# Hybrid attention trunk on eight cores: the place of the band outputs' split, the buffer of the odd sparse heads' probabilities, and the banks of the last transposes

### What does this kernel compute?

```python
proj = x @ w_in + b_in        # x: 1024 x 2048
qa, ka, va, ga, qb, kb, vb, gb, qi, ki, wi = split(proj)
ya = chunk_relpos_attention(qa, ka, va, rel_bias)      # group A: 8 band heads, dim 128
yb = indexed_sparse_attention(rope(qb), rope(kb), vb,  # group B: 8 sparse heads, one common
                              rope(qi), rope(ki), wi, topk=256)   # key/value head
y = concat([ya * silu(ga), yb * silu(gb)]) @ w_out
ple = sigmoid(x @ w_pg + b_pg) * (p_i @ w_ple)
return layer_norm(ALPHA * x + y + ple, ln_g, ln_b)
```

### What was edited?

The two late banks change places: the second bank of the turns is 2, that of the odd sparse heads' value products 3. The turns alternate from `kb_turn 0` on (after V7's fourth step of eight) and not from V7's own turns. `kb_turn 1` comes two steps later, QB0's turn one step earlier. The split of the band outputs moves from the first step of GB1 to the first step of PG3. The first sparse head's `scale` and second `turn` come one step earlier. Odd sparse heads' probabilities go to `kb`, so head 9's exp waits for `kb_turn 1` and no longer for the split of `y`, and the load of `ln_g`, into `kb` and `vb`, waits for the last head's second turn and the split of `v` and no longer for both splits.

```diff
-LATE_RING, PV_BANK_2, TURN_BANK_2 = 2, 2, 3
+LATE_RING, PV_BANK_2, TURN_BANK_2 = 2, 3, 2
...
-stages.append((start["V7"] + 5 if b == "QB0" else end[b] + (7 if b == "QB1" else 4), ("block_turn", b)))
+stages.append((start["V7"] + 4 if b == "QB0" else end[b] + (7 if b == "QB1" else 4), ("block_turn", b)))
...
-stages += [(v7 + 3, ("kb_turn", 0)), (v7 + 4, ("kb_turn", 1)), (e + 1, ("b_split", "v")), (e + 9, ("b_split", "y"))]
+stages += [(v7 + 3, ("kb_turn", 0)), (v7 + 6, ("kb_turn", 1)), (e + 1, ("b_split", "v")), (start["PG3"], ("b_split", "y"))]
 for i in range(H_B):
     at = e + 3 + B_PERIOD[0] * i // B_PERIOD[1]
     sooner = 1 if i == H_B - 1 else 0
-    stages += [(at + n - sooner * (what in ("y_hi", "y_lo")), (what, H_A + i)) for what, n in B_STAGES.items()]
-    stages += [(at + n, ("turn", H_A + i, r)) for r, n in enumerate(B_TURNS)]
+    stages += [(at + n - sooner * (what in ("y_hi", "y_lo")) - (i == 0 and what == "scale"), (what, H_A + i)) for what, n in B_STAGES.items()]
+    stages += [(at + n - (i == 0 and r), ("turn", H_A + i, r)) for r, n in enumerate(B_TURNS)]
...
-FIRST_LATE_TURN = TURNS.index(("v_turn", H_A - 1, 0))
+FIRST_LATE_TURN = TURNS.index(("kb_turn", 0))
...
 def prob_of(head):
-    return y_f if head >= H_A and head % 2 else prob
+    return kb if head >= H_A and head % 2 else prob
...
 if b == "OB0" and s == (2, 0):
-    pool.wait_ge(b_lo, len(b_parts))
+    pool.wait_ge(b_lo, b_parts.index("v") + 1)
+    pool.wait_ge(turned, turn_no("turn", H_A + H_B - 1, 1) + 1)
     pool.dma_start(ln_g, io["ln_g"].partition_broadcast(P)).then_inc(ln_in, 16)
...
 elif h == H_A + 1:
-    act.wait_ge(b_lo, b_parts.index("y") + 1)
+    act.wait_ge(turned, turn_no("kb_turn", 1) + 1)
```

### What does the profiler show before the change?

The page is one execution under the profiler, slowest core; times in us unless marked ns, Lnnn a source line. Parts: engine busy times, 40 slices in busy tenths (PEclk is TensorE's granted clock), DMA queues, the critical chain, the costliest instruction groups (busy, mean ns, idle before and its releaser), DMA issues.

```text
span 582.2 us, 8642 instructions; the slowest of 8 cores (575.0 to 582.2 us)
## 1 busy us (share of the span) xinstructions
PE 559.0 (96%) x3340; PEld 513.7 (88%) x3340; DVE 430.3 (74%) x649; ACT 276.6 (48%) x394; POOL 109.2 (19%) x80
## 2 busy tenths in 40 slices
PE   6999999999999999999999999999897999999993
PEld 5999999778999989989989989989886788888882
DVE  3677673995435787686688677776479789999997
ACT  4554422685532262262253262262257577686680
POOL 2000620005323016015016025028004100100000
PEclk9899999999999999999999999999999799999997
DMA  8767783999123147256268267164069998999811
GB/s 224 246 185 228 236 170 107 274 326 274 65 74 100 37 159 245 94 163 225 73 176 247 75 178 244 40 209 144 36 202 321 295 362 265 262 328 343 310 60 72
DMA packets 32584, 111.74 MB, mean 192 GB/s; under 512 B 3888, under 2 KB 6336, under 8 KB 32160
## 3 DMA queue, kind: packets, MB, share of 16 engines
q1 hardware_dynamic: 30240, 102.32, 55.8%
q0 software_dynamic: 2304, 8.88, 5.6%
HBM read 110.13 MB, written 1.05 MB: 191 GB/s over the span
## 4 chain that ended last, share of the span: by engine, by line
PE 87%; DVE 6%; DMA 3%; issue 2%; ACT 1%; SPq 0%; DVEq 0%; ACTq 0%
PE banks L661 78%; PE banks L775 3%; PE banks L856 3%; DMA x_home<-in_w_slabs 1%; DVE slab_lo L1023 1%; DMA raw<-in_x_t 1%; PE banks L857 1%; PE banks L820 1%; PE banks L821 1%; DVE row L1325 0%; DVE row L1315 0%; ACT slab_hi L876 0%; DVE score L1211 0%; DVE gate_rows L543 0%; DVE banks L1145 0%
## 5 line engine op out<-in xcount | busy, mean ns | idle before, releaser
L876 ACT CAST slab_hi<-raw 128x1024 fp32r<-128x1024 f32 (+2 forms) x135 | 127.4, 957 | 77.0 <-PE banks L661 56.7
L1023 DVE TENSOR_TENSOR slab_lo<-raw,slab_hi 128x1024 fp32r<-128x1024 f32 (+2 forms) x107 | 113.3, 1074 | 24.7 <-ACT slab_hi L876 15.7
L661 PE MATMUL banks<-slab_hi,x_hi 128*128 128x512 f32 (+3 forms) x330 | 125.7, 381 | 1.1 <-DVE slab_lo L1023 1.1
L661 PE MATMUL banks<-slab_hi,x_lo 128*128 128x512 f32 (+3 forms) x330 | 122.5, 371 | 0.0
L661 PE MATMUL banks<-slab_lo,x_hi 128*128 128x512 f32 (+3 forms) x330 | 122.1, 370 | 0.0
L661 PE MATMUL banks<-x_hi,slab_hi 128*128 128x384 f32 (+1 forms) x512 | 120.7, 312 | 0.1
L661 PE MATMUL banks<-x_hi,slab_lo 128*128 128x384 f32 (+1 forms) x512 | 119.2, 309 | 0.0
L661 PE MATMUL banks<-x_lo,slab_hi 128*128 128x384 f32 (+1 forms) x512 | 119.2, 309 | 0.0
L625 POOL TENSOR_TENSOR slab_lo<-raw,slab_hi 128x1024 fp32r<-128x1024 f32 x28 | 67.8, 2439 | 249.0 <-ACT slab_hi L876 249.0
L661 PEld LDWEIGHTS banks<-x_hi,slab_hi 128*128 128x128 f32 x512 | 79.9, 188 | 0.9 <-issue 0.4
L661 PEld LDWEIGHTS banks<-x_hi,slab_lo 128*128 128x128 f32 x512 | 79.3, 188 | 0.0
(11 more groups left out here) (198 smaller groups left out, 720.6 us busy)
## 6 DMA issues: line engine op xcount, KB each, us to landing
raw<-in_w_slabs SPq DMA_DIRECT2D x119, 512.0 KB, 5.6
x_home<-in_w_slabs SPq DMA_DIRECT2D x40, 512.0 KB, 8.8
row<-in_w_slabs SPq DMA_DIRECT2D x13, 512.0 KB, 5.6
raw<-in_x_t SPq DMA_DIRECT2D x11, 512.0 KB, 4.7
bias_row<-in_b_rows POOLq DMA_DIRECT2D x13, 256.0 KB, 6.8
row<-in_x_t SPq DMA_DIRECT2D x4, 512.0 KB, 5.5
raw<-in_w_first SPq DMA_DIRECT2D x12, 164.0 KB, 4.3
toeplitz<-in_toep POOLq DMA_DIRECT2D x8, 128.0 KB, 4.9
```

The source lines that it names most:

```text
L661: last = nc.tensor.matmul(o, ll if p == 2 else lh, rl if p == 1 else rh, start=first and p == 0 and opens, stop=final and p == 2 and closes)
L876: last = nc.scalar.copy(h, raw_of(n)[:, at])
L1023: last = nc.vector.tensor_tensor(l, raw_of(n)[:, at], f(h), ALU.subtract)
```

### How long did it take before?

| | before |
|---|---|
| median of 3 runs | 584.96 us (583.72 to 588.07) |
| profiled execution's own time | 584.28 us |
| its span, slowest core (core 5) | 582.2 us |
| spans of the 8 cores | 580.2, 575.0, 577.8, 580.3, 575.5, 582.2, 581.5, 575.7 us |
| mean granted TensorE clock of core 5 | 0.982 of full |
| busy share: TensorE / VectorE / ScalarE / GpSimd | 96% / 74% / 48% / 19% |
| chain that ended last | PE 87%, DVE 6%, DMA 3%, issue 2% |

### What was expected?

TensorE was taken to set the time where the change acts; 1.5 + 4.3 + 2.8 = 8.6 us on the slowest core, cut to 7.4 us, gave 584.96 - 7.4 = 577.6 us, range 574 to 582.

### Faster or slower?

Change in run time: -0.52%.

| | before | changed |
|---|---|---|
| median | 585.41 us (14 runs) | 582.78 us (14 runs) |
| ratio | | 0.9948, 95% interval 0.9929 to 0.9967 |
| profiled execution's own time | 584.28 us | 581.89 us |
| spans of the cores | 575.0 to 582.2 us | 573.3 to 580.0 us |

The change makes the kernel faster by 2.6 us at the medians, 3.0 us by the ratio. Forecast were 7.4 us, with 574 to 582 us. A later series of the same kernel gave 581.53 us and 0.9958 (0.9936 to 0.9979), beside 585.16 us for the kernel before. Ratios, and the means over executions further down, leave out the executions in which the cores of a die had a clearly lower granted clock and took longer (593.60 and 597.97 us among the 14 of the changed kernel).

The account below looks back on a forecast made before the run.

Parts of the forecast that it names:

- a wait among V7's transposes: In V7 TensorE waits for a transposed tile's low half; two banks and wider-spaced turns were to remove 1.5 us.
- a wait ahead of head 8's value products: At the first sparse head TensorE waits on VectorE's queue; moving the split and reordering were to remove all 4.3 us.
- TensorE's clock after it: Behind the first sparse head's wait the clock is 0.57 over 8 us; removing the wait was to return 2.8 us.
- other cores and what might come back: Cores with smaller waits gain less and some wait returns elsewhere, so 8.6 us was cut to 7.4 us.
- the part for head 8: At the first sparse head, the moved split and earlier scale and turn were to save 4.3 us of wait, 2.8 of clock.
- its reader is nine steps off: In PG3 the split's 1.77 us lands on a VectorE nine tenths busy, but its reader OA0 is some nine steps off.
- the place and the releaser of both waits: TensorE waits 1.5 us in V7, transposes sharing one bank, and 4.3 us before the first sparse head's products, on VectorE.
- the order on VectorE as a cause of the one at head 8: Split (1.77 us), next head's "least" (1.22 us) and slab (1.28 us) stand ahead of the awaited subtraction, together 4.3 us.
- late loads of the layer norm's rows cost nothing: The rows of layer norm's gain are loaded later, still ahead of their use; no cost was set against this.

Follow-up runs that it names:

- a variant with the split in PG3: Changed kernel with GB1's bias row fetched ahead of GpSimd's rotary, run on the chip whose clock dips: 591.13 us, ratio 0.9939.
- the second trace of the changed kernel: The changed kernel run once more, unedited, on a chip without clock dips, beside the kernel before: 581.53 us, ratio 0.9958.
- the three variants that were to be told apart: Changed kernel with GB1's bias row fetched first, head 9's scale and second turn one step earlier, or both: 591.13, 591.10, 591.41 us on the dipping chip.

### Why was the prediction wrong?

The prediction took 7.4 us off: 1.5 us for a wait among V7's transposes, 4.3 us for a wait ahead of head 8's value products, 2.8 us for TensorE's clock after it, less 1.2 us for other cores and what might come back. Measured were 2.6 to 3.6 us at the medians of two series.

**Main cause: the wait moved one head on.** Head 8's wait did go (0.46 us was left on one core of one trace, nothing to speak of elsewhere), and its stage, from head 7's value products to head 8's, became 3.84 us shorter (17.02 to 13.18 us, mean of eight cores). But TensorE then arrived at head 9's value products earlier and waited there for the same kind of half (the low half of the turned probabilities, made on VectorE), 2.25 us as a mean and up to 3.54 us; in the kernel before no core waited at that place. That head 8's wait had given VectorE the time there is argued from the order of the work. The failing step is "some of the wait should come back elsewhere, so I take 7.4 us": the chain behind head 8 wasn't followed at TensorE's new speed. VectorE's queue ahead of head 9 hung on the bias row of the block GB1, which GpSimd fetched behind 7.4 us of rotary (on one core the row released VectorE 10.6 us after the fetch was issued): VectorE idled 1.0 to 2.9 us for it on five of the eight cores. The kernel before already shows how near that was: the change brought the eviction that adds the row 7.2 us forward on one core, and the fetch only 4.8 us. With the fetch put ahead of the rotary, and nothing else, the kernel took 579.59 us and the mean wait fell to 0.79 us (ratio 0.9874 to 586.45 us for the kernel before, against the change's 0.9958 to 585.16 us). The rest of the wait is the order on VectorE: with head 9's scale and second turn one step earlier as well no wait ahead of head 9's products was left, at 578.94 us, ratio 0.9907; that is 6.2 us less than the kernel before.

**Most of the clock's cost was not given back.** The 2.8 us rested on a clock of 0.57 over 8 us behind head 8's wait. That fall went with the wait and came again behind head 9's: 0.66 over 8.8 us on core 5. The stage from head 9 to 10 took 13.88 us and not 12.49. It goes with the wait: the five cores with 2.6 us of waiting or more took 14.10 to 15.62 us for it, the three with 0.7 to 1.7 us 12.5 us; with the bias row first, though, one core took 14.12 us after a wait of only 1.66 us. As an estimate from the stage means, the fall cost 2.2 us behind head 8 before (the stage from head 8 to 9 took 15.21 us, against 13.06 us now if its wait is taken off) and costs 1.4 us behind head 9 now, so some 0.8 us came back and not 2.8.

**V7 was overrated by a quarter, and still carries most of the result.** For the wait among V7's transposes 1.5 us were forecast, 1.11 us came (21.01 to 19.90 us): the second bank lets the transposes run ahead to V7's own, which wait 0.58 us for the eviction of V. This part alone, on the kernel before, gave 583.65 us and 0.9967, and 2.1 of the 2.8 us that the whole change took off the mean span of the cores (579.3 us before, 577.2 us with this part, 576.5 us with all). So the part for head 8, from which 7.1 of the 8.6 us were expected, added some 0.7 us; in single traces even that doesn't show (from V7 to the end 154.28 us with it, 154.10 us without).

**The split of the band outputs isn't free in PG3.** The prediction set nothing against it. That its reader is nine steps off was right and didn't matter; it delays head 12's turned half, which stands behind it on VectorE. TensorE waits 0.2 us there and about as long ahead of head 13's products, and the stages from head 10 to 15 take 0.8 us more (65.54 to 66.35 us). With the split put back (on another chip, beside a variant with the split in PG3) the stages from head 11 to 13 took 0.7 us less.

**Right** were the place and the releaser of both waits, the order on VectorE as a cause of the one at head 8, and that late loads of the layer norm's rows cost nothing (25.65 and 25.66 us for the end). Where head 8's wait was up to 4.5 us, 1.9 us of it are the order: with the part in V7 alone, a core that lacked slabs for only 0.3 us waited 1.9 us. The rest is put down to late slabs, as a core that lacked them for 3.9 us waited 3.7 us, but that is argued; one that lacked them for 3.3 us waited 2.0 us. Whether the moved split or the earlier turn removed the wait stays open. An estimate from the traces says that both were needed: in the second trace of the changed kernel the awaited half is done only 0.05 to 1.27 us ahead of head 8's products (in the first up to 2.04 us, on one core). That is less than the split's 1.77 us, and less than the 2.5 us of the next head's "least" (1.22 us) and a slab (1.28 us) that the earlier turn passes.

### What carries over to other kernels?

When a wait goes, walk the same queue to its next reader at the new pace, and look at what that reader's inputs hang on in the other engines' queues; a load issued behind long work on the same engine is harmless only as long as somebody else is late. Price the clock's fall with the last long wait of a chain, since a wait further on can bring it back. Compare stages as means over the cores where the slowest core changes from run to run, and try the cheap part of a change alone.

### What did the hardware show beside this?

The same split of 128 x 1024 elements took 1.77 us in GB1, while GpSimd ran its rotary, and 1.22 us in PG3, while it did not. Core 5 of the changed kernel:

```profile
498.73 1.22 DVE L1295 TENSOR_TENSOR x_lo<-y_prob,x_hi 128x1024 fp32r<-128x1024 f32 x1
```

Not every such operation got longer. In the kernel before, core 5, slab subtractions of the same size that began ahead of a piece of the rotary kept their 1.2 us, and the piece took 1.6 us where others took 0.7:

```profile
444.15 1.22 DVE L1023 TENSOR_TENSOR slab_lo<-raw,slab_hi 128x1024 fp32r<-128x1024 f32 x1
447.58 1.21 DVE L1023 TENSOR_TENSOR slab_lo<-raw,slab_hi 128x1024 fp32r<-128x1024 f32 x1
```

```profile
444.33 1.65 POOL L542 TENSOR_TENSOR block_row<-block_row,own_tab 128x256 f32<-128x256 f32 x1 [38.24 <-DVE block_row L1117]
447.74 1.64 POOL L544 TENSOR_TENSOR block_row<-block_row,own_tab 128x256 f32<-128x256 f32 x1
449.34 0.71 POOL L545 TENSOR_TENSOR block_row<-block_row,own_tab 128x256 f32<-128x256 f32 x1
```

The split began at 445.29 us, while the first of these pieces was still at work, and there it was VectorE that took longer. The Trainium skill's page "SBUF — State Buffer", section "SBUF: two separate sides", says that a VectorE operation with two SBUF inputs and a GpSimd operation that reads SBUF exclude each other on a shared port pair. The split has two such inputs, and the trace agrees: in these rows the side that began second is the one that took longer (1.77 us for 1.22, 1.64 and 1.65 us for 0.71).

One chip granted 0.81 in stretches with TensorE busy from end to end and took 595.09 us for the kernel before, against 585.16 us on the other. The Trainium skill's page "TensorE: Matmul & The Clock Gate", section "Seeing it yourself", names a peak-current limit of 13/16 of the clock for a whole die when its cores run dense products. The 0.81 agrees with that figure. That the other chip granted 1.00 nearly all the time in its traced executions, under the same load, does not.

On the chip with the dips the three variants that were to be told apart took 591.1 to 591.4 us and none waited for head 9, so a variant that helps elsewhere looked like one that doesn't. That the slower TensorE gave VectorE the time is the likely reason and not shown, as the changed kernel was not run there; with the split back in GB1 six cores did wait for head 9 even on that chip.
